# A hybrid decoder step: order of the first load, of the per-layer turnings and of the norm constants

## The diff under test

Three orders are changed; no arithmetic is. The unit matrix `ident` is loaded ahead of the first tile of x. In the task list two of the four later turnings of the per-layer input (`p_T`) go in front of the last tile's `x1_T`, and two between it and the router; before, all four stood behind the router. Of the norm vectors only the first norm's two are loaded behind the first tile, with `router_b` and `pick` right behind them and ahead of the other four tiles; the second norm's two come after the per-layer weights, counted on another semaphore, and VectorE waits for them ahead of the second norm.

```diff
     first, final = TILE_ORDER[0], TILE_ORDER[-1]
     t += [("p_T", first), ("ple_gate", first), ("ple_proj", first)]
-    t += [("x1_T", (final, h)) for h in range(2)] + [("router", 0)]
-    t += [("p_T", i) for i in TILE_ORDER[1:]] + [("affinity", 0)]
+    t += [("p_T", i) for i in TILE_ORDER[1:3]] + [("x1_T", (final, h)) for h in range(2)]
+    t += [("p_T", i) for i in TILE_ORDER[3:]] + [("router", 0), ("affinity", 0)]
...
         def _(sp):
+            sp.dma_start(ident, C["c_ident"]).then_inc(const_in, 16)
             for i in range(NT):
                 sp.dma_start(xtok[0:token_rows(i), i, :], x_rows(i)).then_inc(x_in[i], 16)
-                if i == 0:
-                    sp.dma_start(ident, C["c_ident"]).then_inc(const_in, 16)
...
+            def load_vectors(names, k0, signal):
+
+                for k, name in enumerate(names):
+                    sp.dma_start(ln[:, k0 + k, :], A[name].partition_broadcast(P).rearrange("p o c -> p (o c)")).then_inc(signal, 16)
+
             sp.wait_ge(branch_added, 4 * N_UNITS)
             for i in TILE_ORDER:
                 sp.dma_start(res[0:token_rows(i), i, :], x_rows(i)).then_inc(x_in[i], 16)
                 if PLACE[i] == 0:
-                    for k, name in enumerate(("ln1_g", "ln1_b", "ln2_g", "ln2_b")):
-                        sp.dma_start(ln[:, k, :], A[name].partition_broadcast(P).rearrange("p o c -> p (o c)")).then_inc(late_in, 16)
-            sp.dma_start(router_b, A["router_b"].unsqueeze(0).partition_broadcast(P).rearrange("p o c -> p (o c)")).then_inc(late_in, 16)
-            sp.dma_start(pick, C["c_pick"]).then_inc(late_in, 16)
+                    load_vectors(("ln1_g", "ln1_b"), 0, late_in)
+                    sp.dma_start(router_b, A["router_b"].unsqueeze(0).partition_broadcast(P).rearrange("p o c -> p (o c)")).then_inc(late_in, 16)
+                    sp.dma_start(pick, C["c_pick"]).then_inc(late_in, 16)
...
             sp.dma_start(ple_p, A["ple_w_proj"][0].rearrange("(k p) c -> p k c", p=P)).then_inc(ple_in, 16)
+            sp.wait_ge(w_out_in, 16)
+            load_vectors(("ln2_g", "ln2_b"), 2, w_out_in)
...
                 elif kind == "router":
-                    pe.wait_ge(late_in, 96)
+                    pe.wait_ge(late_in, 64)
...
                     if PLACE[a] == 0:
-                        dve.wait_ge(late_in, 96)
+                        dve.wait_ge(late_in, 64)
...
+            dve.wait_ge(w_out_in, 48)
             for i in range(NT):
                 m = token_rows(i)
                 x = res[0:m, i, :]
```

## The program it belongs to

```python
def channel_and_ple(x, mix, p_l, ln1_g, ln1_b, ln2_g, ln2_b, router_w, router_b,
                    w_gate, w_up, w_down, ple_gate, ple_proj):
    x = layer_norm(x * DEEPNORM_ALPHA + mix, ln1_g, ln1_b)
    N, T, _ = x.shape
    ffn = moe_ffn(x.reshape(N * T, D_MODEL), router_w, router_b, w_gate, w_up, w_down).reshape(N, T, D_MODEL)
    ple = jax.nn.sigmoid(x @ ple_gate) * (p_l.astype(x.dtype) @ ple_proj)
    return layer_norm(x * DEEPNORM_ALPHA + ffn + ple, ln2_g, ln2_b)

# the layer, in order
parts = split_projection(x @ w_in)
y_conv, y_dil, y_nsa = ...          # short convolution, dilated windows, sparse attention
x = channel_and_ple(x, merge_branches(parts, y_conv, y_dil, y_nsa, *branch_w), p_l, *tail)
```

## Baseline

| what | before |
|---|---|
| median of three runs | 1232.49 us |
| the profiled execution: its time, its span | 1233.64 us, 1231.6 us |
| TensorE matmul, busy share of the span | 97% |
| TensorE weight load | 59% |
| VectorE | 39% |
| ScalarE | 18% |
| share of TensorE in the chain that ended last | 90% |
| DMA traffic over the span | 211.17 MB, 171 GB/s |

### Profiler output for the unedited kernel

The page is one execution under the profiler, slowest core; times in us unless marked ns, Lnnn a source line. Parts: engine busy times, 40 slices in busy tenths (PEclk is TensorE's granted clock), DMA queues, the critical chain, the costliest instruction groups (busy, mean ns, idle before and its releaser), DMA issues.

```text
span 1231.6 us, 16404 instructions
## 1 busy us (share of the span) xinstructions
PE 1189.5 (97%) x6294; PEld 721.0 (59%) x6294; DVE 474.7 (39%) x1271; ACT 223.1 (18%) x564; POOL 129.2 (10%) x221
## 2 busy tenths in 40 slices
PE   7999999999999999999999999999999999999976
PEld 5777777755666667767677777444543334233322
DVE  5485555200277773222354444444511101011116
ACT  1000000100267883323211111001001000000000
POOL 0000035130220003030000000000030000010020
PEclk8999999999999999999999999999899999999998
DMA  9712433270702006553290300820286999999924
GB/s 284 123 54 87 95 111 100 61 213 1 192 9 68 1 2 202 169 165 100 78 291 17 137 1 1 283 98 35 109 258 264 425 427 426 429 424 429 420 96 176
DMA packets 91411, 211.17 MB, mean 171 GB/s; under 512 B 18560, under 2 KB 65280, under 8 KB 85029
## 3 DMA queue, kind: packets, MB, share of 16 engines
q1 hardware_dynamic: 79430, 179.80, 41.4%
q0 software_dynamic: 11904, 30.33, 8.0%
HBM read 191.77 MB, written 16.73 MB: 169 GB/s over the span
## 4 chain that ended last, share of the span: by engine, by line
PE 90%; DVE 4%; DMA 2%; issue 1%; ACT 1%; SPq 1%; POOL 0%; DVEq 0%; ACTq 0%; POOLq 0%
PE ps L1153 16%; PE ps L1607 13%; PE ps L667 11%; PE ps L1466 9%; PE ps L1408 8%; PE ps L1616 6%; PE ps L1164 5%; PE ps L1477 4%; PE ps L1238 3%; PE ps L1273 3%; PE ps L1249 3%; PE ps L1194 1%; PE ps L1343 1%; DMA arena<-c_neg_dram 1%; DMA arena<-c_pick_dram 1%
## 5 line engine op out<-in xcount | busy, mean ns | idle before, releaser
L1153 PE MATMUL ps<-arena 128*128 128x288 f32 x840 | 209.0, 410 | 0.6 <-DVE arena L2048 0.3
L1153 PEld LDWEIGHTS ps<-arena 128*128 128x128 f32 x840 | 160.4, 192 | 46.0 <-issue 2.1
L1607 PE MATMUL ps<-arena 128*32 128x512 f32 (+2 forms) x992 | 154.7, 594 | 0.9 <-DVE arena L2650 0.9
L667 PE MATMUL ps<-arena 128*128 128x512 f32 (+3 forms) x456 | 152.3, 545 | 0.2 <-DVE arena L2621 0.2
L1466 PE MATMUL ps<-arena 128*128 128x288 f32 x448 | 113.5, 406 | 0.5 <-DVE arena L2286 0.5
L667 PEld LDWEIGHTS ps<-arena 128*128 128x128 f32 (+1 forms) x456 | 66.8, 173 | 80.5 <-issue 79.2
L1607 PEld LDWEIGHTS ps<-arena 128*32 128x32 f32 (+2 forms) x992 | 48.2, 121 | 104.8 <-issue 104.7
L1466 PEld LDWEIGHTS ps<-arena 128*128 128x128 f32 x448 | 85.0, 190 | 24.4 <-DVE arena L2286 1.0
L1408 PE MATMUL ps<-arena 128*128 128x288 f32 x384 | 99.0, 408 | 0.0
L1408 PEld LDWEIGHTS ps<-arena 128*128 128x128 f32 x384 | 70.5, 190 | 20.0 <-issue 2.8
L2089 DVE SCALAR_TENSOR_TENSOR arena<-ps,arena 128x288 f32<-128x288 f32 x105 | 47.9, 457 | 82.4 <-PE ps L1153 81.4
(11 more groups left out here) (274 smaller groups left out, 1130.7 us busy)
## 6 DMA issues: line engine op xcount, KB each, us to landing
arena<-expert_w_gate_dram SPq DMA_DIRECT2D x16, 2048.0 KB, 14.3
arena<-expert_w_up_dram SPq DMA_DIRECT2D x16, 2048.0 KB, 18.3
arena<-expert_w_down_dram SPq DMA_DIRECT2D x16, 2048.0 KB, 17.0
arena<-w_in_dram SPq DMA_DIRECT2D x12, 1024.0 KB, 11.8
arena<-w_in_dram SPq DMA_DIRECT2D x4, 2048.0 KB, 11.1
y_d<-arena POOLq DMA_DIRECT2D x11, 512.0 KB, 11.4
arena<-w_in_dram SPq DMA_DIRECT2D x3, 1536.0 KB, 8.3
arena<-x_prompt_dram SPq DMA_DIRECT2D x8, 512.0 KB, 8.3
```

The lines of the kernel that those rows point to most:

```text
L667: return lambda k: nc.tensor.matmul(product_rows(n, i, h)[:, 0:w], lhs(k)[:, i * P:i * P + m], rhs(k, h), start=(k == 0), stop=(k == chunk ...
L1153: mm = nc.tensor.matmul(bank(n, 0)[:, 0:HALF], lhs[:, k, :], rhs[:, k, :], start=(k == 0), stop=(k == 3))
L1607: mm = nc.tensor.matmul(ps[rows, up_bank(p, j), :], xgT[p % 3][:, k, rows], matrix(r, j)[:, k, :], start=(k == 0), stop=(k == KC - 1))
```

## Expected

TensorE, busy for 97% of the span, was taken to bound the kernel, so only its waits at three places could be won. The sum was 1232.5 - 1.0 - 0.3 = 1231.2 us with the start at 0, range 1228.6 to 1233.8 us.

## On the chip

Run time stayed within half a per cent, down by 0.44%.

The changed kernel takes 1226.1 us (median of 20 executions, 1223.8 to 1229.9) against 1232.4 us (20 executions, 1227.9 to 1234.9). The ratio is 0.9956 with a 95% interval of [0.9946, 0.9966]. The forecast was 1231.2 us, in a range of 1228.6 to 1233.8 us: the way was right, the size was four to five times too small.

A forecast was written before the change was run, and what follows sets the result against it.

The forecast's parts named there:

- First norm, "minus 1.0 us": At the first norm: VectorE's norm begins some 6 us earlier and TensorE's wait of 1.0 us goes, minus 1.0 us.
- Start, "I count 0": At the start, unit matrix first: total bytes stay the same, bias table's last piece still lands at 15.69 us; 0 us.
- Router, "about minus 0.3 us": Around the router: serial path no shorter, router perhaps 0.2 us later, recovering clock worth perhaps 0.3 us; together minus 0.3 us.
- The way to slower: Router waits for the bank, low clock lasts into first gate product: 2 us lost against 1 won, 1233.5 us.

## Review

### Why the prediction was wrong

The main cause of the gain, about half of it or somewhat more, is the order of the norm's loads. Moved alone they gave 0.9976 [0.9959, 0.9992] of the time before; with them put back the changed kernel took 0.9975 [0.9961, 0.9990] of the time before, instead of 0.9956. A least-squares fit with one term for each part, over the 189 executions of all nine kernels, makes them worth 3.4 us (± 0.9) of the 5.6 us that it gives the three parts together. The forecast gave them 1.0 us. The rest, 0.25% with the norm's loads put back, belongs to the unit matrix and the turnings together; neither of the two is clear of no difference when moved alone.

**First norm, "minus 1.0 us": mechanism right, size wrong; this is the step that failed most.** The forecast said that VectorE waits for a small constant queued behind big loads, that TensorE waits 1.0 us for the first normed tile because of it, and that this wait goes. It goes: none of the four traced kernels with the new order of these loads has it, and the norm's first statistics begin 10.7 us behind the start of the first output product instead of 16.5, some 6 us earlier, as forecast. But 1.0 us was one execution's value. The five traced kernels with their old order waited 1.0, 1.2, 2.1, 1.4 and 1.7 us, 1.5 us on average. Behind the two longest waits (1.7 and 2.1 us) the granted clock fell to its lower level of 1.2 GHz, and the following output product took 15.70 us instead of 14.00; behind the three shorter ones it did not. That is 1.7 us in two of five, 0.7 us on average. The Trainium skill, in "TensorE: Matmul & The Clock Gate", section "HAM oscillation — how this bites in real kernels", describes a TensorE that waits for loads and starts the next products at the low clock. The traces here agree in part: the clock was low behind two of the five waits, and with the wait of 2.1 us it fell only about 1 us into the product (granted 1.00 from 797 to 798 us, 0.50 from 799 to 801). A third piece lies outside the span: the time of an execution exceeds its span by 2.05 to 2.09 us on average in every kernel with the old order of these loads, and by 1.68 to 1.69 in every kernel with the new one, so 0.4 us more; what makes it is not shown. The three pieces are 1.5 + 0.7 + 0.4 = 2.6 us, within the bounds of 3.4 ± 0.9, at their low end. The traces roughly bear out the first two: from the first output product to the first expert the four with the new order took 160.8 us on average and the five with the old order 162.7, though the two groups overlap. With the mean clock as one more term the fit leaves the norm's loads 2.7 us (± 0.6), where the first and third pieces make 1.9; some 0.8 us are not accounted for.

**Start, "I count 0": the step does not hold, but the start is not the main cause either.** The forecast said that the bytes ahead of the bias table's last piece are the same, so its landing stays at 15.69 us. It landed at 13.17 us in the changed kernel, and the projection went on 3.6 us earlier: 2.5 us by the landing and 1.1 by the bias rows behind it, which ran at a granted clock of 1.00 instead of 0.50. Most of that is scatter: with the order at the start unchanged, the bias rows began at 15.82, 14.11, 14.63 and 15.33 us in four kernels (14.97 on average), with the unit matrix first at 13.30, 14.58, 13.44 and 13.30 (13.66 on average). By these averages of four traces each, whose ranges overlap, the order itself is worth about 1.3 us, and 1.2 us (± 0.9) by the fit over all executions. Alone it gave 0.9988 [0.9969, 1.0008]; with the unit matrix put back the changed kernel still took 0.9956 of the time before. What failed is the argument from equal bytes: the landing moved from 15.69 to 13.98 us between two kernels with the same loads in the same order ahead of it, so the bytes alone do not fix it. With another short constant loaded first and the unit matrix still between the tiles, the landing stayed late (15.46 us) and the time was 1.0001 [0.9988, 1.0013] of that before. That landing lies among those of the old order, and by the fit the extra load is worth 0.6 us (± 1.4), so it cannot be told apart from the unit matrix's 1.2 us; why the landing comes earlier with the unit matrix first stays open.

**Router, "about minus 0.3 us": the waits came as forecast, the gain in clock did not, and the time does not settle it.** The turning that reuses the bank of the 64-token tile's projection did wait for it (1.7 us), and the router did start later behind that projection, 4.44 us instead of 3.97, so 0.5 us where 0.2 was forecast. The 0.3 us supposed that the low clock in the router recovers; its products took 3.68, 3.73, 3.68 and 2.15 us in the four traced kernels with the new order of the turnings, and 3.46, 2.15, 3.60, 2.86 and 2.15 us in the five with the old one. From the end of that projection to the first expert the five took 85.7 us on average, the four 85.7 as well: what is lost at the router comes back in shorter stretches at the low clock behind the ranks. Alone the new order of the turnings gave 0.9997 [0.9981, 1.0013]; with the turnings put back the changed kernel took 0.9969 [0.9955, 0.9983]. By the fit it is 1.0 us (± 0.9), and 0.3 (± 0.7) at an equal clock. Whether this part helps at all stays open.

**The way to slower.** The forecast feared the bank's wait and a low clock that lasts into the first gate product. Both came: in three of the four traced kernels with the new order of the turnings that product took 15.70 us instead of 14.00. They cost nothing in the sum, by the 85.7 us on both sides: in the kernel before the low clock came later, 0.68 and 0.50 granted around the ranks (876 to 884 us), and in the changed one it was 1.00 at the same work.

**The range.** Terms read off one execution were added to a median, and the range of ± 2.6 us left nothing for the chance that each term was an unlucky reading; single executions of the kernel before lie between 1227.9 and 1234.9 us. The clock was counted at 0.3 us, as a part of the router's term. Of the 5.6 us that the fit gives the three parts, 3.6 remain at an equal clock, so about 2 us go along with the clock. The mean granted clock was 0.9870 before (35 executions) and 0.9897 after (20, in another group of runs); by the fit, in which 0.001 of mean clock goes with 0.76 us, that difference goes with 0.76 x 2.7 = 2.1 us. How much of it the change itself brings is shown only for the 0.7 us at the first norm.

### What to carry to other kernels

Queue loads in the order of their first reader, and look at who waits for the last of a bundle: a constant of 8 KB behind some four megabytes cost more than the wait that the trace put down to it, since a low clock followed the wait in two of five traces. A wait read off one trace is one draw; where a term of a forecast is around 1 us and the executions scatter by 7, read it from several profiles, and do not credit a part of a change with a difference that kernels without that part show as well. Undo each part alone as well as doing it alone: the undoing corrected the verdict on the start, which a comparison of the two traces had put at half of the gain.

### What the runs showed of the hardware

- A wait of 1.7 or 2.1 us of TensorE was followed by a stretch at the lower clock (0.61 granted in a window of 4 us, 0.75 and 0.76 in two), waits of 1.0 to 1.4 us at the same place were not.
- The length of the wait alone does not decide it: ahead of the router all five traced kernels with the old order of the turnings waited 2.8 to 2.9 us, and its 32 products behind it took 2.15 us in two of them, where the clock stayed up, and 2.86, 3.46 and 3.60 us in the others.
- The landing of a 0.1 KB piece near the start of the kernel moved by 1.7 us between kernels with the same order of loads ahead of it (15.69 and 13.98 us).
- The time of an execution beyond its span fell from 2.07 to 1.69 us with the norm's loads reordered, in every one of the kernels; the reason stays open.
